# Exchanging the halves of a rotary unit: ScalarE copies in place of a TensorE permutation

**Profiler page.** How to read it: one execution, slowest core, us unless ns; L and a number is a source line. 1 busy time by engine, 2 the same in 40 slices (tenths; PEclk the granted TensorE clock), 3 DMA queues, 4 the chain that set the end, 5 groups by cost and what they waited for, 6 DMA issues and landing times.

```text
span 2581.4 us, 58956 instructions; the slowest of 8 cores (2571.8 to 2581.4 us)
## 1 busy us (share of the span) xinstructions
PE 2515.6 (97%) x21268; PEld 1746.1 (68%) x21268; DVE 1477.3 (57%) x2408; ACT 1074.3 (42%) x2080; POOL 510.7 (20%) x519
## 2 busy tenths in 40 slices
PE   6999999999999999999999999999999999999997
PEld 4666677777777777777778766666666666644444
DVE  5866657886655444657888644566666666610004
ACT  5766565444455555565445514522222222200001
POOL 0012333330000000333331264400000100012220
PEclk9999999999999999999999999999999999999999
DMA  9966324442223222334445643834434544274443
GB/s 256 285 139 161 91 83 108 103 111 52 54 58 77 42 48 54 72 84 100 116 102 142 180 82 67 213 69 80 79 70 82 93 78 81 47 192 74 75 80 133
DMA packets 104123, 265.39 MB, mean 103 GB/s; under 512 B 12336, under 2 KB 36512, under 8 KB 103328
## 3 DMA queue, kind: packets, MB, share of 16 engines
q0 software_dynamic: 33696, 111.20, 25.2%
q1 hardware_dynamic: 70144, 150.42, 19.9%
HBM read 346.71 MB, written 26.05 MB: 144 GB/s over the span
## 4 chain that ended last, share of the span: by engine, by line
PE 90%; DMA 5%; DVE 2%; issue 1%; ACT 1%; POOL 1%; SPq 0%; DVEq 0%; ACTq 0%; POOLq 0%
PE ps L1273 24%; PE ps L880 19%; PE ps L889 14%; PE ps L1310 10%; PE ps L1064 5%; PE ps L1034 4%; PE ps L1183 3%; PE ps L902 2%; PE ps L1326 1%; DMA sb_wk<-wh 1%; PE ps L1153 1%; PE ps L1172 1%; DMA sb_xp<-xr 1%; PE ps L1076 1%; DMA csk_d<-sb_cs 1%
## 5 line engine op out<-in xcount | busy, mean ns | idle before, releaser
L1725 DVE TENSOR_TENSOR sb_dacc<-sb_P,sb_dacc 128x516 f32<-128x516 bf16 x576 | 449.0, 780 | 212.8 <-ACT sb_P L1403 154.4
L880 PE MATMUL ps<-sb_x,sb_wk 128*128 128x512 bf16 x1920 | 460.7, 380 | 7.6 <-DVE sb_cs L1614 4.7
L889 PE MATMUL ps<-sb_wv,sb_x 128*128 128x128 bf16 x7168 | 449.7, 219 | 1.7 <-DMA sb_wv<-wh 1.2
L889 PEld LDWEIGHTS ps<-sb_wv,sb_x 128*128 128x128 bf16 x7168 | 423.8, 98 | 16.0 <-issue 3.4
L1273 PE MATMUL ps<-sb_xg,sb_wsb 128*128 128x344 bf16 x2496 | 365.6, 309 | 0.0
L1273 PEld LDWEIGHTS ps<-sb_xg,sb_wsb 128*128 128x128 bf16 x2496 | 244.2, 98 | 119.8
L880 PEld LDWEIGHTS ps<-sb_x,sb_wk 128*128 128x128 bf16 x1920 | 185.9, 98 | 183.3 <-issue 11.7
L1310 PE MATMUL ps<-sb_aT,sb_wd 128*128 128x512 bf16 x1232 | 266.1, 379 | 0.0
L1402 ACT ACTIVATE sb_P<-ps,sb_fb,sb_rS 128x258 bf16<-128x258 f32 x320 | 181.4, 567 | 183.1 <-PE ps L1034 152.9
L1064 PE MATMUL ps<-sb_P,sb_VV 128*128 128x258 bf16 (+1 forms) x1280 | 243.5, 272 | 6.5 <-DVE sb_P L1707 4.2
L1578 ACT ACTIVATE sb_y<-sb_t,sb_convb,sb_convw 128x1024 f32<-128x1024 f32 x88 | 109.3, 1242 | 327.0 <-DVE sb_t L1948 326.9
(11 more groups left out here) (207 smaller groups left out, 3122.3 us busy)
## 6 DMA issues: line engine op xcount, KB each, us to landing
sb_xp<-xr SPq DMA_DIRECT2D x64, 512.0 KB, 10.9
sb_cs<-csk_d SPq DMA_DIRECT2D x64, 512.0 KB, 3.7
sb_wsb<-wup POOLq DMA_DIRECT2D x52, 512.0 KB, 6.9
sb_wd<-wdn POOLq DMA_DIRECT2D x64, 352.0 KB, 6.3
sb_m<-mask_d SPq DMA_DIRECT2D x42, 258.0 KB, 4.0
sb_cs<-csq_d SPq DMA_DIRECT2D x32, 258.0 KB, 3.0
sb_hT<-xh SPq DMA_DIRECT2D x4, 2064.0 KB, 26.1
hres_d<-sb_hT SPq DMA_DIRECT2D x16, 516.0 KB, 18.8
```

The source lines that it names most:

```text
L880: ins = pe.matmul(ps[:, BANK[i], 0:n], lhsT=w[:, kc, :], rhs=src[:, kc, c0:c0 + n], start=(kc == 0), stop=(kc == KC - 1))
L889: ins = pe.matmul(ps[:, BANK[i], 128 * t:128 * t + 128], lhsT=src[:, kc, c0:c0 + 128], rhs=wvv[:, kc, :], start=(kc == 0), stop=(kc == KC ...
L1725: dve.tensor_tensor(out=dacc[:], in0=P[:], in1=dacc[:], op=ALU.add).then_inc(s_da, 1)
```

**Old kernel.**

| what | value |
|---|---|
| lowest timed run | 2582.13 us |
| profiled execution, its own time | 2582.38 us |
| its span on the slowest core | 2581.4 us |
| PE (TensorE matmul) busy | 2515.6 us, 97% |
| DVE (VectorE) busy | 1477.3 us, 57% |
| ACT (ScalarE) busy | 1074.3 us, 42% |
| POOL (GpSimd) busy | 510.7 us, 20% |
| chain that ended last: PE | 90% |

**Reference program.**

```python
def rope(x, pos):
    half = HEAD_DIM // 2                       # 64 of 128
    inv = ROPE_THETA ** (-jnp.arange(half, dtype=jnp.float32) / half)
    ang = pos.astype(jnp.float32)[:, None] * inv[None, :]
    cos, sin = jnp.cos(ang), jnp.sin(ang)
    xf = x.astype(jnp.float32)
    x1, x2 = xf[..., :half], xf[..., half:]
    out = jnp.concatenate([x1 * cos - x2 * sin, x2 * cos + x1 * sin], axis=-1)
    return out.astype(x.dtype)

def reference(...):
    ...
        qa = rope(split_heads(qa, N_MOBA_HEADS), pos)
        ka = rope(split_heads(ka, N_MOBA_HEADS), pos)
    ...
```

**Modification.** The permutation matmul and its matrix are gone. ScalarE writes the exchanged halves into the unit's bank from the bf16 copy, in two operations of 64 partitions each: partitions 64 to 127 of `kbf` to partitions 0 to 63 of the bank, then the other half. It does so right after the exponentials of the step, in the step in which TensorE permuted. Everything that waited for the permutation waits for the second copy instead.

```diff
-    def pe_perm(R):
-        n = rope_n(R)
-        i = UNO[RUNITS[R]]
-        pe.wait_ge(s_kbf, R + 1)
-        pe.matmul(ps[:, BANK[i], 0:n], lhsT=rperm[:], rhs=kbf[R % 2][:, 0:n], start=True, stop=True).then_inc(s_perm, 1)
...
                 pe_rows(h, kind, idx, lo, mid)
-            if pr is not None:
-                pe_perm(pr)
...
             if R >= 2:
-                act.wait_ge(s_perm, R - 1)
+                act.wait_ge(s_exch, R - 1)
                 act.wait_ge(s_cos, R - 1)
...
+    def act_exchange(R):
+        n = rope_n(R)
+        i = UNO[RUNITS[R]]
+        act.wait_ge(s_kbf, R + 1)
+        for a in (0, 64):
+            ins = act.activation(out=ps[a:a + 64, BANK[i], 0:n], in_=kbf[R % 2][64 - a:128 - a, 0:n], func=AF.Copy)
+        ins.then_inc(s_exch, 1)
+
     def act_heads():
...
                 for h, kind, i, lo, hi, pr in WORK.get(n, []):
+                    if pr is not None:
+                        act_exchange(pr)
                     if hi == FULL[kind]:
...
     def dve_rot(R):
...
-        dve.wait_ge(s_perm, R + 1)
+        dve.wait_ge(s_exch, R + 1)
```

More of the change, by code:

```diff
@@ L272, in build_program @@
     pastb_d = din("pastbias", [128, 144]); past01_d = din("past01", [128, 144], BF16); own01_d = din("own01", [128, 144], BF16)
-    identf_d = din("identf", [128, 128]); identb_d = din("identb", [128, 128], BF16); rperm_d = din("rperm", [128, 128], BF16); onesb_d = din("onesb", [128, 128], BF16)
+    identf_d = din("identf", [128, 128]); identb_d = din("identb", [128, 128], BF16); onesb_d = din("onesb", [128, 128], BF16)
     onesf_d = din("onesf", [128, 128]); triext_d = din("triext", [128, 130], BF16); hm_d = din("hm", [128, 4], BF16)
@@ L312, in build_program @@
     s_zb, s_ze, s_sp, s_cum, s_Tb, s_E, s_Es, s_C = (sem(n) for n in ("zb", "zexp", "softplus", "cum_psum", "totals", "E_psum", "E", "C"))
-    s_unit, s_kbf, s_perm, s_cos, s_rot, s_rope, s_V = (sem(n) for n in ("unit", "kbf", "perm", "cos_part", "sin_part", "roped", "V"))
+    s_unit, s_kbf, s_exch, s_cos, s_rot, s_rope, s_V = (sem(n) for n in ("unit", "kbf", "exchanged", "cos_part", "sin_part", "roped", "V"))
     s_ksumb, s_gm, s_m8, s_ge, s_maskv, s_mT, s_fb = (sem(n) for n in ("ksumb", "gate", "top8", "chosen", "maskv", "maskT", "fox_bias"))
@@ L338, in over @@
         return place(name, shape, dt, off)[0]
-    identb = new("identb", [128, 128], BF16); onesb = new("onesb", [128, 128], BF16); rperm = new("rperm", [128, 128], BF16)
+    identb = new("identb", [128, 128], BF16); onesb = new("onesb", [128, 128], BF16)
     triext = new("triext", [128, 130], BF16); hm = new("hm", [128, 4], BF16); halov = new("halov", [128, 1], F32)
@@ L615, in sp_const @@
         for t_, d_ in [(trif, trif_d), (order4, order_d), (onesf, onesf_d), (kbias, kbias_d.rearrange("p (a b) -> p a b", a=4)),
-                       (identb, identb_d), (rperm, rperm_d), (triext, triext_d), (hm, hm_d), (halov, halov_d)]:
+                       (identb, identb_d), (triext, triext_d), (hm, hm_d), (halov, halov_d)]:
             sp.dma_start(out=t_[:], in_=d_).then_inc(s_const, 16)
@@ L1097, in pe_before @@
                 elif kind == 'C':
-                    pe.wait_ge(s_const, 16 * 9)
+                    pe.wait_ge(s_const, 16 * 8)
                     pe.wait_ge(s_sp, 1)
@@ L1808, in dve_before @@
         dve_q(0, 2)
-        dve.wait_ge(s_const, 16 * 9)
+        dve.wait_ge(s_const, 16 * 8)
         dve.wait_ge(s_E, 1)
@@ L2074 @@
     x = f(x); mem = f(mem)
-    rp = np.zeros((128, 128), np.float32)
-    for m_ in range(128):
-        rp[(m_ + 64) % 128, m_] = 1.0
     tri = (np.arange(128)[:, None] <= np.arange(128)[None, :]).astype(np.float32)
@@ L2102 @@
         "bfr": np.ascontiguousarray(np.tile(f(b_f).reshape(1, 8), (128, 1))),
-        "identf": np.eye(128, dtype=np.float32), "identb": np.eye(128, dtype=np.float32).astype(NPBF), "rperm": rp.astype(NPBF), "onesb": np.ones((128, 128), NPBF),
+        "identf": np.eye(128, dtype=np.float32), "identb": np.eye(128, dtype=np.float32).astype(NPBF), "onesb": np.ones((128, 128), NPBF),
         "onesf": np.ones((128, 128), np.float32), "trif": tri,
```

**After the run.** The edit hardly moved the run time (-0.29%).

The change made the kernel slightly faster: 0.9971 of the time before, 95% interval 0.9958 to 0.9984, which is 7.5 us of 2582.4 (4 to 11 us). The forecast was 13 us. Of 14 executions of each kernel the lowest took 2578.48 us before and 2572.20 us after. Single executions at a lowered clock on one half of the chip, up to 3054.8 us for the kernel before and 2981.8 us for the one after, are left out of this ratio and of all that follow.

A forecast was written before the change was run, and what follows sets the result against it. The prediction took TensorE to bound the kernel where the change acts: 17.4 us of removed matmuls less 4 us for later VectorE work gave about 13 us gained, 2569 us against 2582, range 2560 to 2590.

The forecast's parts named there:

- TensorE bounds the stretch: Tighter of the two rotary stretches: TensorE busy 235.58 of 240 us, VectorE 191.72, ScalarE 123.21.
- removed matmuls are worth their distance to the next one: 96 permutation matmuls on TensorE: 64 at 0.217 us and 32 at 0.11 us, 17.4 us, all on the path.
- 192 ScalarE operations: Added copies on ScalarE: 0.597 and 0.378 us each, 1.19 us per K unit, 0.76 per Q unit, about 100 us.
- ScalarE has the room: ScalarE goes from half to some two thirds busy; copies behind the exponentials hold up nothing in their own step.
- The sine product waits longer: VectorE's product after the exchange: copies end at 608.6 where it began at 608.30; next mask some tenths of a microsecond later.
- the 4 us: Amount taken off the 17.4 us gain for VectorE's later masks, part of which TensorE pays for in crowded steps.
- Crowded steps make TensorE pay: In steps with V copies and reciprocals, TensorE pays for part of VectorE's lateness; within the 4 us taken off.
- The other side: Each K unit's late sine product or exponentials hold TensorE 0.6 us: 38 us loss against 17 gained, about 2603 us.

**Why the prediction was right or wrong.**

The prediction had the direction right and too large a gain: 2569 us against 2582, 13 us, where 7.5 us were measured. **The main cause of the measured outcome:** TensorE gets 15.7 us back from the removed matmuls and loses 7.7 us again, most of them because the sine product now ends 0.94 us later on average and holds the unit's PSUM bank longer: TensorE waits 6.9 us for it, where it waited 0.8. These figures are for the stretch from the first to the last scores (of attention, start to start), in which the whole difference lies. With ScalarE's copies kept but sent to a spare tile, so that the product is early, this stretch fell from 1289.7 to 1282.6 us and the wait to 0.6; in the kernel before, with ScalarE's copies added only to make the product that late, it rose from 1297.7 to 1306.0 us and the wait to 8.2. The stretch is taken from one execution of each kernel. The mean span of a core over 3 to 17 executions of each gives the same order and smaller sizes: 14.4 us back, 6.5 lost again, 4.8 of these by the late product.

- *TensorE bounds the stretch, so removed matmuls are worth their distance to the next one, 0.217 and 0.11 us, 17.4 us in all.* Nearly right. With the matmuls removed and nothing put in their place, the stretch of the scores shrank by 15.7 us; TensorE's idle time rose by 1.5 us. Pricing them by their recorded durations of 379 and 271 ns would have given twice as much.
- *192 ScalarE operations, each as long as the copy of the same width over 128 partitions, about 100 us.* Right: 593 ns against 597, and 100.7 us in all.
- *ScalarE has the room.* Nearly right: with all the copies made and the product not waiting for them, the stretch is within 0.6 us of that without any copy, and the mean span within 1.7 us.
- *The sine product waits longer, VectorE reaches the next mask some tenths of a microsecond later, and TensorE pays 4 us for it.* Right in kind; this is the step that failed, by its size: 7.7 us (6.5 by the mean spans). No sum led to the 4 us; they rested on a timeline of one permutation, a Q unit in an ordinary step, with 1.19 us for a K unit set into it. At that very place the exchange turned out to cost nothing: it was over while VectorE still added. Where a head changes, the exchange stands behind the exponentials and the output copy, and in one such step of the trace VectorE idled 0.86 us and began the product 2.45 us behind the step's scores instead of 1.47. In the mean of 96 units the product ended 0.94 us later. One step of the 40 of a head, step 2, took 5.6 us of the 8.9 us of added idle time, since there the next V unit needs the very bank. The prediction priced VectorE's next mask and did not mention the bank.
- *Crowded steps make TensorE pay (V copies, reciprocals).* Half right. Crowding mattered through the output copy ahead of the exchange, not through late exponentials: in the kernel with the copies sent aside those are as late, and most of the price is gone. Late exponentials do cost where they are made later still: with the copies placed ahead of them the wait for the bank was gone, and only 3.5 of the 7.7 us came back.
- *The other side: 0.6 us for each K unit, 38 us of loss; over 2% slower at three times that per unit.* Far off. TensorE lost 7.7 us over 96 units, 0.08 us each, and two steps of a head made 8.4 of the net 8.9 us of added idle time: most of the late products cost nothing. The last part is a slip besides: 2% are 52 us, which with the 17.4 gained makes 69 us or 1.08 us for each of 64 K units, under twice 0.6.

The wait for the bank makes about six of the 7.1 us between the kernel after and the one with the copies sent aside (6.9 against 0.6). What is not settled: how the rest divides between VectorE's later masks and its longer sums (below), and how large the whole is, 4.8 or 7.1 us.

**What to carry to other kernels.**

A job moved from a full engine to one with room can cost more by the position that it gets in the new engine's order than by its busy time: here 100 us of ScalarE time cost 0.6 to 1.7 us, and a result that came 0.94 us later cost 5 to 7. Price such a move from the crowded steps and not from a typical one: look for the step in which the new engine has most ahead of the job, and for whoever next wants the buffer that the job's consumer holds. A kernel that makes the work but lets nobody wait for it, and its converse with the old kernel and the new wait, separate the two costs.

**What the runs showed of the hardware.**

ScalarE's copy from bf16 in SBUF takes 593 ns for 512 elements when it writes fp32 into PSUM, and 627 ns when it writes bf16 into SBUF (381 against 417 ns at 258 elements), at 64 partitions each: 34 to 36 ns more, whatever the width. A copy over 64 partitions is hardly shorter than one over 128: between the same two places the kernel with one copy in place of two has 601 ns as the median of its copies, where the halves have 593.

With a later product more of VectorE's additions fall together with GpSimd's sum of the unit. VectorE's running sums (two operands in SBUF), 697 ns in the median, took 447.7 us in all before, 469.4 us after, 448.2 us with the copies sent aside and 467.1 us in the kernel before with a late product (means of eight cores). In the kernel after, at 487.03 us of core 1, the first of two takes 0.69 us; GpSimd's sum begins during it and is recorded with 1.57 us (1.32 in the median of the kernel before); the second begins during GpSimd's sum, takes 1.58 us and ends 0.56 us behind it. The Trainium skill, "SBUF — State Buffer", section "SBUF: two separate sides", has the two engines share one pair of ports as an exclusive lock held for a whole instruction; the trace agrees roughly: behind GpSimd's sum the second one needed 0.56 us where a free one takes 0.70. Whether the longer sums cost the kernel anything is not settled. With the copies ahead of the exponentials they took 465.9 us, and still the stretch was 3.5 us shorter than in the kernel after, so that part of the loss does not come through them; for the rest no run separates them from the late product.
